# A hybrid diffusion layer on eight cores: a feature-major gMLP mixer, attention with a row maximum, and half of the up weights cast ahead

### What is the reference?

```python
def rmsnorm(x, g): return x * rsqrt(mean(x * x) + EPS) * g
def modulate(h, shift, scale): return h * (1 + scale) + shift

def chunk_gmlp(u, v, ln_g, ln_b, w_s, b_s):          # chunks of 128 tokens, 8 groups of 128 features
    v = layernorm(v, ln_g, ln_b)
    mixed = jnp.einsum('gpq,bnqgd->bnpgd', w_s, vc) + b_s.T[None, None, :, :, None]
    return u * mixed.reshape(Bn, L, A_WIDTH)

# window_gqa, one block of 128 queries; 16 heads of 64, 4 key heads; keys: 3 blocks of 128 and 256 context keys
s_loc = jnp.where(mask, einsum('bqkrd,bskd->bkrqs', qn, kn) * scale, -1e30)
s_ctx = einsum('bqkrd,bskd->bkrqs', qn, k_ctx) * scale
logits = jnp.concatenate([s_loc, s_ctx], axis=-1)
m = jnp.maximum(jnp.max(logits, axis=-1, keepdims=True), sink_l)
p = jnp.exp(logits - m)
denom = jnp.sum(p, axis=-1, keepdims=True) + jnp.exp(sink_l - m)
out = jnp.einsum('bkrqs,bskd->bqkrd', p / denom, vals)

# reference(): x (8, 4096, 1024), one sample on each core
mod = jax.nn.silu(c) @ w_ada[l] + b_ada[l]; sh1, sc1, g1, sh2, sc2, g2 = jnp.split(mod[:, None, :], 6, axis=-1)
h = modulate(rmsnorm(x, norm1_g[l]), sh1, sc1)
u_a, v_a, q, k, v, gates = jnp.split(h @ w_in[l], [OFF_VA, OFF_Q, OFF_K, OFF_VB, OFF_GATE], axis=-1)
y_a = chunk_gmlp(jax.nn.gelu(u_a), jax.nn.gelu(v_a), ...)
y_b = window_gqa(rope_2d(q), rope_2d(k), v, k_ctx, v_ctx, attn_sink[l])
g_a, g_b = jnp.split(jax.nn.sigmoid(gates + b_merge_gate[l]), 2, axis=-1)
x = x + g1 * ((g_a * (y_a @ w_proj_a[l]) + g_b * (y_b @ w_proj_b[l])) @ w_out[l])
h2 = modulate(rmsnorm(x, norm2_g[l]), sh2, sc2)
# 16 experts of width 2048, each takes the 512 tokens of highest softmax affinity
x = x + g2 * expert_choice_ffn(h2, w_router[l], w_exp_gate[l], w_exp_up[l], w_exp_down[l])
return rmsnorm(x, final_g)
```

### What was edited?

Stage 0 is folded into stage 1: only four of twelve blocks of w_ada come first, the others are summed on DVE one per superblock. Stage 1 works on 8 superblocks of 512 tokens; u, the gate and the projection are made feature-major (features are the output partitions), so that no transposes of the gated product are left and biases are per partition. The transposed, modulated input hT is stored for stage 2, which loads it and no longer norms and transposes x. Weights of stage 2 are loaded in the last superblock of stage 1, and those for the context keys at the start. Stage 2 runs in 16 steps for a tile, one head a step: scores are made queries by keys (two products, 384 and 256 columns, keys padded to 128 partitions), DVE adds the mask and takes the row minimum of the negated scores in one instruction, ACT exponentiates 640 columns with that as bias and sums them, PE transposes the five blocks back, one of three is copied out by DVE and two by ACT, and the product with V has 512 columns and 128 output partitions. Denominators are inverted, broadcast by POOL, transposed and copied out (R). Sixteen more casting transfers, of half of the up weights, go ahead: 48 in all, two of them in each of the first seven superblocks and the rest in stage 2. In stage 4 that half arrives as bfloat16, and of the other 12 pieces of an expert DVE casts 8 and ACT 4. Stage 5 works in place on blocks of 512 rows.

```diff
     def pool_cast_to(upto):
+        while cast_n[0] < min(upto, 3 * NE):
+            ex, j = divmod(cast_n[0], 3)
+            if j == 0:
+                pool.dma_start(out=wu_s[ex], in_=wuv[ex, :, :, D:2 * D]).then_inc(s_cast, 16)
+            else:
+                c = slice((j - 1) * 8, j * 8)
+                pool.dma_start(out=wd_s[ex][:, c, :], in_=wdv[ex, :, c, :]).then_inc(s_cast, 16)
             cast_n[0] += 1
...
+            order1 = [("v", i) for i in range(8)] + [("u", i) for i in range(4)]
+            for f in range(4):
+                order1 += [("m", f), ("u", f + 4)]
+            order1 += [("m", f) for f in range(4, 8)] + [("mod", 0), ("g", 0)]
+            for f in range(4):
+                order1 += [("g", f + 1), ("p", f)]
+            for f in range(4, 8):
+                order1 += ([("g", f + 1)] if f < 7 else []) + [("p", f), ("x", 2 * f - 8), ("x", 2 * f - 7)]
+            seq1 = [("x", 0, k) for k in range(8)] + [("c", 0, q) for q in range(4)]
+            for s in range(NS1):
+                seq1 += [(kind, s + (kind == "x"), i) for kind, i in order1 if kind != "x" or s + 1 < NS1]
...
+            def pe_bank1(kind, s, i):
+                n = place1[kind, s, i]
+                if n >= 8:
+                    pe.wait_ge(*freed1(*seq1[n - 8]))
+                return ps[n % 8]
...
+            def stage1_pool():
+                pool.wait_ge(s_wb[0], 16)
+                pool_w(wA[0], winv[:, :, 1024:2048], s_w[0])
+                pool.wait_ge(s_wb[1], 32)
+                pool_w(wA[1], winv[:, :, 0:1024], s_w[1])
+                pool_w(wA[2], winv[:, :, 3584:4608], s_w[2])
+                pool_w(wA[3], wpav, s_w[3])
+                pool_w(wkv, winv[:, :, 3072:3584], s_wk)
+                for s in range(NS1):
+                    pool.wait_ge(s_p1, done1("v", s, 7))
+                    if s + 1 < NS1:
+                        pool_cast_to(2 * s + 2)
+                pool_w(wA[0], winv[:, :, 2048:3072], s_w[0])
+                pool.wait_ge(s_p1, done1("u", NS1 - 1, 7))
+                pool_w(wA[1], winv[:, :, 4608:5632], s_w[1])
+                pool.wait_ge(s_p1, done1("g", NS1 - 1, 7))
+                pool_w(wA[2], wpbv, s_w[2])
...
+            def pe_v(s, i):
+                j, h = divmod(i, 2)
+                o = pe_bank1("v", s, i)
+                if i == 0:
+                    pe.wait_ge(s_hta, 4 * s + 4)
+                    pe.wait_ge(s_htd, 4 * s + 4)
+                    if s == 0:
+                        pe.wait_ge(s_bias, 9)
+                        pe.wait_ge(s_w[0], 128)
+                pe_acc(o, [(hTs[s % 2][:, k, j * 128:(j + 1) * 128], wA[0][:, k, half(h)]) for k in range(8)]).then_inc(s_p1, 1)
+            def pe_u(s, f):
+                o = pe_bank1("u", s, f)
+                if s == 0 and f == 0:
+                    pe.wait_ge(s_w[1], 128)
+                pe_acc(o, [(wA[1][:, k, f * 128:(f + 1) * 128], hTs[s % 2][:, k, :]) for k in range(8)]).then_inc(s_p1, 1)
+            def pe_m(s, f):
+                o = pe_bank1("m", s, f)
+                if f == 0:
+                    pe.wait_ge(s_vh, 4 * s + 4)
+                    pe.wait_ge(s_bias, 1)
+                for j in range(4):
+                    i = pe.matmul(o[:, j * 128:(j + 1) * 128], vhat[:, j, f * 128:(f + 1) * 128], wsT[:, f, :], start=True,
+                                  stop=True)
+                i.then_inc(s_p1, 1)
+            def pe_modsum(s):
+                o = pe_bank1("mod", s, 0)
+                pe.wait_ge(s_msum, s + 1)
+                pe.matmul(o, ones_f[:], macc[:], start=True, stop=True).then_inc(s_p1, 1)
+            def pe_p(s, f):
+                o = pe_bank1("p", s, f)
+                if f == 0:
+                    pe.wait_ge(s_ya, 8 * s + 8)
+                    if s == 0:
+                        pe.wait_ge(s_w[3], 128)
+                pe_acc(o, [(wA[3][:, k, f * 128:(f + 1) * 128], yaT[:, k, :]) for k in range(8)]).then_inc(s_p1, 1)
...
+                for s in range(NS1):
+                    for i in range(8):
+                        pe_v(s, i)
+                    for f in range(4):
+                        pe_u(s, f)
+                    for f in range(4):
+                        pe_m(s, f)
+                        pe_u(s, f + 4)
+                    for f in range(4, 8):
+                        pe_m(s, f)
+                    pe_modsum(s)
+                    pe_g(s, 0)
+                    for f in range(8):
+                        if f < 7:
+                            pe_g(s, f + 1)
+                        pe_p(s, f)
+                        if f >= 4 and s + 1 < NS1:
+                            pe_x(s + 1, 2 * f - 8)
+                            pe_x(s + 1, 2 * f - 7)
...
+            def act_ht(s, k):
+                act.wait_ge(s_p1, done1("x", s, k))
+                if k == 0:
+                    act.wait_ge(s_ab, 2)
+                    if s >= 2:
+                        act.wait_ge(s_p1, done1("g", s - 2, 7))
+                        act.wait_ge(s_hst[s % 2], 16 * (s // 2))
+                act.activation(out=hTs[s % 2][:, k, :], in_=ps[bank1("x", s, k)], func=AF.Identity, bias=B1[:, k, 0:1],
+                               scale=A1[:, k, 0:1]).then_inc(s_hta, 1)
...
+                dve.tensor_scalar(out=hTs[s % 2][:, k, :], in0=ps[bank1("x", s, k)], scalar1=A1[:, k, 0:1],
+                                  scalar2=B1[:, k, 0:1], op0=ALU.mult, op1=ALU.add).then_inc(s_htd, 1)
...
+                    dve.wait_ge(V.sem, V.n)
+                    i = dve.scalar_tensor_tensor(out=macc[:], in0=wblk[:, k, :], scalar=sc[:, k, 0:1], in1=macc[:],
+                                                 op0=ALU.mult, op1=ALU.add)
+                    if k < 7:
+                        V.inc(i)
+                i.then_inc(s_msum, 1)
...
+            def dve_v(s):
+                for j in range(4):
+                    for h in range(2):
+                        dve.wait_ge(s_gv, 8 * s + 2 * j + h + 1)
+                        V.inc(dve.bn_stats(out=bst[:, j, h, :], in_=vs[:, j, half(h)]))
+                dve.wait_ge(V.sem, V.n)
+                for j in range(4):
+                    V.inc(dve.bn_aggr(out=mv[:, j, :], in_=bst[:, j].rearrange("p a b -> p (a b)")))
+                dve_rstd(mv[:, :, 1], vrs[:], tmp[:], 4, 1.0)
+                dve.wait_ge(V.sem, V.n)
+                if s >= 1:
+                    dve.wait_ge(s_p1, done1("m", s - 1, 7))
+                for j in range(4):
+                    dve.tensor_scalar(out=vhat[:, j, :], in0=vs[:, j, :], scalar1=mv[:, j, 0:1], scalar2=vrs[:, j:j + 1],
+                                      op0=ALU.subtract, op1=ALU.mult).then_inc(s_vh, 1)
+            def dve_ya(s, f):
+                n = 8 * s + f
+                dve.wait_ge(s_p1, done1("m", s, f))
+                if n >= 1:
+                    dve.wait_ge(s_ya, n)
+                dve.scalar_tensor_tensor(out=tb[:].rearrange("p (j q) -> p j q", j=4),
+                                         in0=ps[bank1("m", s, f)].rearrange("p (j q) -> p j q", j=4),
+                                         scalar=lng[:, f:f + 1], in1=biasT[:, f, :].unsqueeze(1).to_broadcast([128, 4, 128]),
+                                         op0=ALU.mult, op1=ALU.add).then_inc(s_t, 1)
+                dve.wait_ge(s_t, n + 1)
+                dve.wait_ge(s_gu, n + 1)
+                if f == 0 and s >= 1:
+                    dve.wait_ge(s_p1, done1("p", s - 1, 7))
+                dve.tensor_tensor(out=yaT[:, f, :], in0=tb[:], in1=uT[:, f % 4, :], op=ALU.mult).then_inc(s_ya, 1)
+            def dve_ma(s, f):
+                n = 8 * s + f
+                dve.wait_ge(s_p1, done1("p", s, f))
+                dve.wait_ge(s_tg, n + 1)
+                if n >= 3:
+                    dve.wait_ge(s_mst[n % 3], 16 * (n // 3))
+                dve.scalar_tensor_tensor(out=mab[:, n % 3, :], in0=ga[:, f % 2, :], scalar=1.0, in1=ps[bank1("p", s, f)],
+                                         op0=ALU.add, op1=ALU.mult).then_inc(s_ma, 1)
...
+                for s in range(NS1):
+                    more = s + 1 < NS1
+                    dve_msum(s)
+                    dve_v(s)
+                    for f in range(8):
+                        dve_ya(s, f)
+                    dve_mod(s)
+                    if more:
+                        dve_xhat(s + 1)
+                    for f in range(8):
+                        dve_ma(s, f)
+                        if more and f >= 4:
+                            dve_ht(s + 1, 2 * f - 7)
...
+            OFF_P = {1: ("kv", 0), 4: ("q", 0), 6: ("q", 1), 8: ("KT", 0), 12: ("QT", 0)}
+            OFF_M = {0: ("gb", 1, 1), 3: ("gb", 1, 2), 5: ("pb", 1, 0), 7: ("gb", 1, 3), 9: ("pb", 1, 1), 11: ("pb", 1, 2),
+                     13: ("pb", 1, 3), 19: ("wo", 1, 0), 21: ("wo", 1, 1), 23: ("wo", 1, 2), 25: ("wo", 1, 3),
+                     27: ("gb", 0, 0), 14: ("hT", 2, 0), 15: ("hT", 2, 1), 16: ("rt", 2, 0), 29: ("hT", 2, 2),
```

(195 more changed lines are left out.)

2051 lines of the change are left out of this document (899 added, 1152 removed).

### Where does the old version spend its time?

The page is one execution under the profiler, slowest core; times in us unless marked ns, Lnnn a source line. Parts: engine busy times, 40 slices in busy tenths (PEclk is TensorE's granted clock), DMA queues, the critical chain, the costliest instruction groups (busy, mean ns, idle before and its releaser), DMA issues.

```text
span 4434.4 us, 58008 instructions; the slowest of 8 cores (4363.1 to 4434.4 us)
## 1 busy us (share of the span) xinstructions
PE 3306.5 (75%) x17785; PEld 1621.1 (37%) x17785; DVE 1893.1 (43%) x4981; ACT 1373.7 (31%) x2795; POOL 627.1 (14%) x630
## 2 busy tenths in 40 slices
PE   4777777725677767777767773599999989999990
PEld 4333333312333333333333332344444444444440
DVE  0255555524444554444555443433343333333335
ACT  0044444414444444444444433211111111111113
POOL 1011111111111111111111110211121111211010
PEclk9888888866888888888888885699999999999995
DMA  8544444482222222322222226399999999999959
GB/s 197 180 78 104 83 103 88 94 172 53 63 63 63 63 68 75 82 66 63 64 66 79 58 58 170 129 229 245 258 260 263 266 255 247 276 252 265 256 144 312
DMA packets 195050, 655.10 MB, mean 148 GB/s; under 512 B 19872, under 2 KB 21696, under 8 KB 190528
## 3 DMA queue, kind: packets, MB, share of 16 engines
q1 hardware_dynamic: 136976, 516.89, 38.8%
q0 software_dynamic: 56864, 134.24, 18.1%
q10 hardware_dynamic: 912, 0.28, 0.0%
HBM read 641.65 MB, written 160.17 MB: 181 GB/s over the span
## 4 chain that ended last, share of the span: by engine, by line
PE 47%; DMA 23%; DVE 15%; issue 8%; ACT 4%; POOL 1%; DVEq 1%; SPq 0%; another core or an unknown queue 0%; ACTq 0%; POOLq 0%
PE ps L124 39%; DMA s_stg<-w_exp_gate 9%; DMA s_stg<-w_exp_up 7%; PE ps L781 3%; DMA s_wblk<-w_ada 2%; ACT s_hT L341 2%; DMA s_xt<-x 2%; PE ps L796 1%; DVE s_qrot L1124 1%; DVE s_rt L1119 1%; DMA s_xin<-acc_s 1%; DVE s_h2f L1186 1%; PE ps L771 1%; ACT s_hT L937 1%; DMA s_xt<-w_out 1%
## 5 line engine op out<-in xcount | busy, mean ns | idle before, releaser
L124 PE MATMUL ps<-s_w,s_hT 128*128 128x512 bf16 x2832 | 760.9, 422 | 250.4 <-ACT s_hT L341 145.1
L124 PE MATMUL ps<-s_wd,s_hTm 128*128 128x512 bf16 x2048 | 473.3, 390 | 72.9 <-DVE s_hTm L1757 72.9
L124 PEld LDWEIGHTS ps<-s_w,s_hT 128*128 128x128 bf16 x2832 | 290.8, 107 | 642.0 <-issue 409.3
L124 PE MATMUL ps<-s_xeT,s_wg 128*128 128x512 bf16 x2048 | 492.2, 384 | 16.8 <-DVE s_wu L1741 15.8
L124 PE MATMUL ps<-s_xeT,s_wu 128*128 128x512 bf16 x2048 | 486.8, 380 | 2.5 <-issue 2.5
L1728 ACT ACTIVATE s_sg<-ps 128x512 f32<-128x512 f32 x256 | 152.9, 597 | 970.5 <-PE ps L124 896.4
L997 ACT ACTIVATE s_PT<-ps 128x512 bf16<-128x512 f32 x632 | 349.4, 600 | 284.3 <-PE ps L781 284.3
L1757 DVE TENSOR_TENSOR s_hTm<-ps,s_sg 128x512 bf16<-128x512 f32 x256 | 175.5, 689 | 409.4 <-PE ps L124 399.2
L124 PEld LDWEIGHTS ps<-s_wd,s_hTm 128*128 128x128 bf16 x2048 | 201.1, 100 | 318.6 <-issue 105.7
L124 PEld LDWEIGHTS ps<-s_xeT,s_wg 128*128 128x128 bf16 x2048 | 201.2, 99 | 265.2 <-issue 29.6
L124 PEld LDWEIGHTS ps<-s_xeT,s_wu 128*128 128x128 bf16 x2048 | 201.3, 98 | 248.4 <-issue 10.1
(11 more groups left out here) (216 smaller groups left out, 4426.7 us busy)
## 6 DMA issues: line engine op xcount, KB each, us to landing
s_stg<-w_exp_gate SPq DMA_DIRECT2D x128, 1024.0 KB
s_stg<-w_exp_up SPq DMA_DIRECT2D x128, 1024.0 KB
wd_s<-w_exp_down POOLq DMA_DIRECT2D x32, 2048.0 KB, 20.9
s_wd<-wd_s SPq DMA_DIRECT2D x32, 2048.0 KB, 29.1
s_xt<-x SPq DMA_DIRECT2D x64, 512.0 KB, 4.6
s_wblk<-w_ada SPq DMA_DIRECT2D x12, 2048.0 KB, 10.1
ma_s<-s_mas SPq DMA_DIRECT2D x32, 512.0 KB, 3.6
s_xres<-x SPq DMA_DIRECT2D x32, 512.0 KB, 5.9
```

The costliest lines, as they stand in the source:

```text
L124: inst = pe.matmul(out, l, r, start=(i == 0), stop=(i == n - 1))
```

### How fast was the old version?

| | before |
|---|---|
| time, median of 3 (lowest to highest) | 4455.08 us (4425.39 to 4457.0) |
| the profiled execution's own time | 4435.49 us |
| its span, slowest core (range of the eight cores) | 4434.4 us (4363.1 to 4434.4) |
| PE, DVE, ACT, POOL busy | 3306.5, 1893.1, 1373.7, 627.1 us |
| mean granted TensorE clock of the eight cores | 0.863 to 0.868 |
| stage 1, 200 to 900 us | products with w_proj_a x470, 16 a tile: 29.4 tiles, 23.8 us each |
| stage 2, 1200 to 2400 us | q evictions x47, 2 a tile: 23.5 tiles, 51 us each |

### What was expected?

TensorE was taken to set the pace in both mixers while kept short of work. Savings of 70, 190, 95, 140 and 30 us gave 4435 - 525 = 3910 us, range 3770 to 4090.

### Did it help?

The edit saved 12.5% of the run time.

| | before | after |
|---|---|---|
| median of the timed executions | 4432.39 us | 3896.85 us |
| ratio, 95% interval | | 0.8753 (0.8722 to 0.8784) |
| span of the profiled execution | 4434.4 us | 3882.1 us |
| PE, DVE, ACT, POOL busy | 3306.5, 1893.1, 1373.7, 627.1 us | 3153.5, 1775.0, 1477.2, 665.3 us |
| granted clock, mean of a core | 0.863 to 0.868 | 0.917 to 0.924 |

The prediction was 3910 us, 3770 to 4090.

A forecast was written before the change was run, and what follows sets the result against it.

The forecast's parts named there:

- Start and gMLP: Start: gMLP begins at about 90 us instead of 160, 70 us less; eight superblocks at 72 us, 190 us less.
- Between the mixers: From gMLP to attention: weights are there, so some 115 us without full work shrink to 20, 95 us less.
- Attention: Stage 2: 45.5 us a tile against 51, with the ends 1510 us against 1650, 140 us less.
- The strongest way to be slower: Attention step serial through DVE, ACT and TensorE, 4.3 us: 69 us a tile, 4625 us in all; slower 0.04.
- Experts: Experts stage: fewer casts on DVE ahead of the last products before down, where TensorE waits 73 us: 30 us less.

### Why was the prediction right, and which of its terms were not?

**The cause of the outcome.** The kernel became 552 us shorter, profile against profile (4434.4 to 3882.1), because TensorE, which sets the pace, stands idle 399 us less (1127.9 to 728.6 us), and is busy 153 us less (3306.5 to 3153.5). Of the idle time, 72 us went from the start, 77 inside the gMLP, about 91 where attention takes over from it, 92 in attention and 66 in the experts. (The trace of the changed kernel's slowest core lacks 324 of 18673 matmul records; two cores of the same execution whose records are complete are busy for 3161 and 3168 us, so some 8 to 15 of the 153 us are idle time.) That is the argument the prediction made: it priced the stages by TensorE's work and asked what waits would go. It gave 3910 us, and the median is 3896.85. The sum is nearer than its terms: attention gave 63 us less than foretold and the experts 73 more, and that these cancel is luck.

**Start and gMLP: foretold 260 us less together, measured 266.** It was foretold that the mixer would start at 90 us, take 72 us for a superblock of 512 tokens and so end at 665; its last result was evicted at 657.0. A product that runs once in each superblock started at 122.15 us in the first, at 210.50 in the second, at 554.09 in the seventh and at 625.79 in the eighth: 71.9 us a superblock over all, 68.7 for the five in the middle. TensorE was busy 63.4 us of the 71.9, where 70 were counted. So the 72 is right, with less work and more waiting than its two parts said. Of the 141 us between first and last gated result, 64 are TensorE's busy time (525.8 to 461.8 us), with fewer transposes and a clock of 0.97 instead of 0.89. Of the idle time, the old kernel had 133 us for ACT's eviction of hT, the transposed input. Putting those transposes one tile earlier in the old kernel gave only 39 us (ratio 0.9912), since TensorE then waited 95 us for ACT's eviction of u, another product of the mixer. So the place of the transposes is not the cause by itself; that the long chain of work on ACT is, which the new mixer shortens, fits both waits but was not run alone.

**Between the mixers: foretold 95 us less, measured 106.** Weights of attention are in place when the gMLP ends, instead of landing afterwards. Before, TensorE stood 80.9 us in one piece there, for DVE's first normalized tile; now its longest wait is 18.0 us, for the load of the stored hT. This is read from the traces, and no run isolates it.

**Attention: foretold 140 us less, measured 77 with its tail; the step that failed.** The prediction put TensorE's work at 43 us a tile and waits at 2.5, 45.5 in all. Measured, first to last exponential, are 46.4 us a tile, of which TensorE is busy 35.3 and idle 11.1. Both terms were mis-sized, in opposite directions. The work was taken from busy times of groups of instructions, and those overlap: in 900 to 2000 us the matmul groups add up to about 1059 us (45.6 a tile), while TensorE is busy 849.4; in the kernel before the same sum is 1014.5 us where TensorE was busy 862.7. In the group measure itself the scores were the term that was low, at 10.0 us a tile instead of 6.5. The waits that went are those for DVE: in 1200 us of the old attention TensorE had waited 131.5, 83.9 and 74.7 us for three of DVE's results. The wait that was missed is for POOL's broadcast of the inverted denominators, 139.8 us in 1100. POOL stood ahead of it for a store of h2 (the normalized input of the experts) out of a single buffer, and the store was slow because in every pair of tiles a casting transfer was issued right between the two copies. With the second copy of h2 moved behind the broadcast, attention took 1350 us instead of 1486 and the kernel 3757 to 3765 us instead of 3877. With only the casting transfers issued eight steps later, the store landed in 2.2 us at the median instead of 7.5, attention took 1400 us and the kernel 3794 to 3809. The Trainium skill, page "DMA: Bandwidth & Descriptors", section "SWDGE vs HWDGE vs iDMA", states that transfers issued by GpSimd and by the other engines go through different queues of one DMA engine, which serves them in turn. The trace agrees in so far as the store, issued by SyncE, took over three times as long with a casting transfer of POOL in flight; the turns themselves are not to be seen in it.

**The strongest way to be slower was said to be a serial step of 4.3 us, by DVE's masked minimum, exponential, transposes and copy.** The step took 2.9 us, and 2.6 with that copy of h2 moved. Cutting DVE's pass to 8 columns on top of it took 88.5 us more out of attention, 0.17 us a head of the 1.03 us that pass and accumulator read take: the row maximum is for the most part hidden, but not free. The Trainium skill, page "TensorE: Matmul & The Clock Gate", section "Part 4: PE-mode transpose", states that transposes on TensorE end in PSUM and need a copy after. This trace shows that copy, 0.70 us on ACT or 0.49 us on DVE a head, and TensorE waits 53 us of 1100 for it.

**Experts: foretold 30 us less, measured 103; the term mis-sized most.** The 103 us are those of the slowest core; by the median of the eight cores they are 80 (1393.5 to 1313.8 us). The reason given was fewer casts on DVE ahead of the last products. What the old kernel shows is that DVE, in its order, stood 206 us for float32 pieces that had not landed, and TensorE 71.8 us for the products that DVE makes behind them; in the changed kernel DVE never stands for a piece, and TensorE's wait is 16.9 us. Two runs show that either of two things is enough. With all twelve casts on DVE, but the up half cast ahead, the experts took 1313.8 us. With the up half as float32 again, but only 8 of the 16 casts on DVE and 8 on ACT, they took 1313.5 to 1313.9 us on six cores, 1318.4 on one and 1345.5 on the slowest. So the bytes sent ahead bought nothing on most cores, and why one core lost 32 us without them is open. The 103 us are 66.5 us of idle time and 35.6 us of busy time, the latter at a granted clock of 1.00 instead of 0.97.

**The casting transfers ahead.** Sixteen more of them, two in each gMLP superblock, entered the prediction with no cost. As placed they cost more than they gave: without them the changed kernel took 3828 to 3829 us instead of 3877. In the gMLP, with none there, it took 497 us instead of 530 (both with the moved copy of h2). Half of that is in the first superblock, where TensorE was busy 22 of 40 us, since DVE waited up to 20.7 us for a store of the gated result, and 39 without. In attention they cost by their step, not by their number.

**Open.** With fast stores TensorE's wait for the broadcast stays at 78 us; part of it is that POOL still stands 48 us for the store, which SyncE issues 5.1 us after the copy, and the rest was not traced. The moved copy of h2 and the up half as float32 were not run together, and two buffers for h2 were not tried.
